# Threshold search by counting, attention inside the second scan, and projection products between the prompt indexer's products

**Profiler page.** The page is one execution under the profiler, slowest core; times in us unless marked ns, Lnnn a source line. Parts: engine busy times, 40 slices in busy tenths (PEclk is TensorE's granted clock), DMA queues, the critical chain, the costliest instruction groups (busy, mean ns, idle before and its releaser), DMA issues.

```text
span 3623.8 us, 55150 instructions
## 1 busy us (share of the span) xinstructions
PE 3409.5 (94%) x21178; PEld 3079.1 (85%) x21178; DVE 1979.2 (55%) x2954; ACT 924.4 (26%) x1354; POOL 221.3 (6%) x235
## 2 busy tenths in 40 slices
PE   7999797889999999999989997978899999999999
PEld 5778676778899999999977785867788999999999
DVE  2169897841245554555422699978311455445553
ACT  1011301100034533333311203021100454333332
POOL 5030000030000000000041200000300000000000
PEclk9989899987999999999999898999889999999999
DMA  5433232352455555555453341423524555555554
GB/s 184 129 115 122 70 126 96 117 180 76 139 173 184 180 191 164 184 180 190 135 175 117 109 139 47 146 87 124 168 89 138 178 184 180 186 167 180 179 193 138
DMA packets 142189, 530.57 MB, mean 146 GB/s; under 512 B 19296, under 2 KB 20576, under 8 KB 141312
## 3 DMA queue, kind: packets, MB, share of 16 engines
q1 hardware_dynamic: 132512, 502.83, 42.1%
q0 software_dynamic: 9216, 25.18, 2.3%
q10 hardware_dynamic: 352, 1.11, 0.1%
HBM read 524.00 MB, written 5.05 MB: 146 GB/s over the span
## 4 chain that ended last, share of the span: by engine, by line
PE 37%; DVE 10%; issue 1%; POOL 1%; ACT 1%; DMA 0%; ACTq 0%; DVEq 0%; SPq 0%
PE main L397 8%; PE main L735 7%; PE main L737 7%; PE main L736 7%; PE main L708 3%; DVE tmp L1102 2%; PE main L421 2%; DVE best_pos L1159 1%; DVE score L1161 1%; DVE top L1157 1%; PE side L686 1%; DVE arena L1110 1%; PE side L497 1%; DVE arena L1135 0%; DVE arena L1111 0%
## 5 line engine op out<-in xcount | busy, mean ns | idle before, releaser
L1308 DVE TENSOR_TENSOR w_ffn_low<-ring,w_ffn_high 128x1024 fp32r<-128x1024 f32 (+1 forms) x480 | 638.5, 1331 | 484.2 <-ACT w_ffn_high L952 483.8
L397 PE MATMUL main<-xn,ring 128*128 128x264 f32 x3648 | 834.9, 392 | 7.6 <-DVE xn L979 7.1
L397 PEld LDWEIGHTS main<-xn,ring 128*128 128x128 f32 x3648 | 704.7, 194 | 135.5 <-issue 11.4
L735 PE MATMUL main<-x_ffn_high,w_ffn_high 128*128 128x264 f32 x2816 | 799.8, 284 | 2.1 <-issue 2.1
L736 PE MATMUL main<-x_ffn_low,w_ffn_high 128*128 128x264 f32 x2816 | 798.4, 284 | 0.0
L737 PE MATMUL main<-x_ffn_high,w_ffn_low 128*128 128x264 f32 x2816 | 798.0, 283 | 0.0
L952 ACT ACTIVATE w_ffn_high<-ring 128x1024 fp32r<-128x1024 f32 (+1 forms) x480 | 548.9, 1144 | 725.8 <-PE main L737 716.4
L735 PEld LDWEIGHTS main<-x_ffn_high,w_ffn_high 128*128 128x128 f32 x2816 | 531.0, 189 | 2.9 <-issue 2.9
L736 PEld LDWEIGHTS main<-x_ffn_low,w_ffn_high 128*128 128x128 f32 x2816 | 531.4, 189 | 0.0
L737 PEld LDWEIGHTS main<-x_ffn_high,w_ffn_low 128*128 128x128 f32 x2816 | 528.6, 188 | 0.0
L735 PE MATMUL main<-hidden_high,w_ffn_high 128*128 128x264 f32 x1408 | 401.7, 285 | 9.1 <-DVE hidden_low L1332 9.1
(11 more groups left out here) (261 smaller groups left out, 2661.7 us busy)
## 6 DMA issues: line engine op xcount, KB each, us to landing
ring<-in_w_up SPq DMA_DIRECT2D x352, 512.0 KB, 3.3
ring<-in_w_in SPq DMA_DIRECT2D x264, 512.0 KB, 3.3
ring<-in_w_down SPq DMA_DIRECT2D x128, 704.0 KB, 4.1
ring<-in_w_br SPq DMA_DIRECT2D x64, 512.0 KB, 3.3
ring<-in_w_out SPq DMA_DIRECT2D x64, 512.0 KB, 3.2
ring<-in_w_glu SPq DMA_DIRECT2D x16, 512.0 KB, 3.3
x<-in_x SPq DMA_DIRECT2D x1, 2112.0 KB, 8.5
out_x<-x SPq DMA_DIRECT2D x1, 2112.0 KB, 6.4
```

What stands on the lines that cost most here:

```text
L397: m = mm(main[seq % 4][:, 0:T], ring[:, slot, k * P:(k + 1) * P], moving(kk), start=kk == 0, stop=kk == chunks * kts - 1)
L735: mm(out, wfh[:, slot, w], high[:, kk, :], start=kk == 0, stop=False)
L1308: tt(wfl[:, s, 0:cols], ring[:, s, 0:cols], wfh[:, s, 0:cols].bitcast(F32), ALU.subtract).then_inc(low_ready, 1)
```

**Timings so far.**

| | before |
|---|---|
| time, median of 3 runs (range) | 3621.19 us (3620.53 to 3621.19) |
| time of the profiled execution | 3625.65 us |
| span of the profiled execution | 3623.8 us |
| mean granted TensorE clock | 0.955 of full |
| TensorE matmul busy | 3409.5 us (94%) |
| VectorE busy | 1979.2 us (55%) |
| ScalarE busy | 924.4 us (26%) |
| TensorE busy in 180 to 240 us | 57.67 of 60, granted clock 0.80 |
| in 420 to 480 us | 46.34 of 60, granted clock 0.77 |
| in 540 to 600 us | 47.41 of 60, granted clock 0.94 |
| in 720 to 780 us | 47.58 of 60, granted clock 0.89 |
| in 1020 to 1800 us (feed-forward) | 773.58 of 780, granted clock 1.00 |
| wait of TensorE for the list of rows of the sample's keys, both layers | 8.2 us |

**Task.**

```python
proj = xn @ w_in                       # 66 blocks of 128 columns: indexer queries and key, u, k, q, v, gates
# indexer, per query: 16 heads of 64
score = einsum(w_idx, relu(q_idx . k_idx_all)) * IDX_SCALE
top_val, top_idx = lax.top_k(score, topk)   # sample: 256 of 2049 keys; prompt: 64 of 256 keys
k_sel, v_sel = gather_kv(top_idx)           # sample: from the paged cache
o = softmax(q . k_sel * HEAD_DIM ** -0.5) @ v_sel
# beside it, a complex linear recurrence over the tokens (the scan), from u
_, _, h_re, h_im = lax.associative_scan(s5_combine, (aa_re, aa_im, bu_re, bu_im), axis=1)
y = h_re @ c_re - h_im @ c_im + d * u
```

**Modification.** Three things are put differently.

- The sample's scores are laid out as 128 partitions (one for each sequence and page) by 129 columns, and the 256th largest of each sequence is found bit by bit: VectorE counts the scores at or above a trial value on each partition, a product with a 0/1 matrix adds the counts of a sequence, and VectorE sets or drops the next bit. There are 32 such sums. Each stands after one unit of the projection on TensorE and in one turn (step) of the first scan on VectorE. A new stage (`pick`) after the scan settles ties, numbers the chosen keys and makes the cache rows with six wider products; the 32 searches by threes are gone.
- The second scan's 35 turns carry the prompt attention's VectorE work, one pair of head and query block in every second turn. Beside it TensorE has 30 units of projection, where it had 24 beside the scan and 18 beside the attention; six blocks are moved ahead, beside the first scan.
- The four K blocks are issued as pairs of products, one pair after each of the 32 products of the prompt's indexer, where they followed as a whole.

```diff
-                        if c == 1:
                             pe.wait_ge(wq_copied, 2)
-                        if c >= 2:
-                            pe.wait_ge(sc_copied, c - 1)
                         pe.wait_ge(dots_relu, c + 1)
-                        mm(side[3 if c % 2 == 0 else 0][0:NS, 0:n], ws[:], rdots[:, c % 2, 0:n], start=True, stop=True).then_inc(sc_ready, 1)
+                        for q in range(4 if c < 4 else 1):
+                            page = 4 * c + q if c < 4 else NPAGES - 1
+                            at = P - NS - NS * page
+                            out = side[3][:, 0:P] if c < 4 else side[3][:, P:NK]
+                            m = mm(out, wide_ws[:, at:at + P], rdots[:, c % 2, q * P:(q + 1) * P] if c < 4 else rdots[:, 0, 0:1],
+                                   start=c == 4 or page == 0, stop=c == 4 or page == NPAGES - 1)
+                        m.then_inc(sc_ready, 1)
...
-                    pe.wait_ge(sc_copied, 2)
...
                             pe.wait_ge(pi_relu, u - 1)
                         mm(side[u % 2][:, 0:(b + 1) * P], proj[r:r + ID, QI + h // 2, b * P:(b + 1) * P],
                            proj[r:r + ID, KI, 0:(b + 1) * P], start=True, stop=True).then_inc(pi_dots, 1)
-                    w_in_blocks(K, 4)
+                        w_in_pair(K + u // 8, 2 * (u % 8))
                     pe.wait_ge(pi_relu, 32)
                     sample_dots(2)
                     for c in range(3, 5):
                         sample_dots(c)
                         sample_scores(c - 1)
                     sample_scores(4)
-                    pe.wait_ge(sc_copied, 5)
                     w_in_blocks(K + 4, 4)
...
-                    w_in_blocks(26, 12)
+                    def counting(i, s):
+                        seq = 26 + s
+                        pe.wait_ge(bank_free[seq % 4], seq // 4 + 1 + i)
+                        for c in range(2):
+                            slot = (2 * seq + c) % 4
+                            pe.wait_ge(w_in[slot], ((2 * seq + c) // 4 + 1) * 16 + i * 32)
+                            for k in range(8):
+                                m = mm(main[seq % 4][:, 0:T], ring[:, slot, k * P:(k + 1) * P], xn[:, 8 * c + k, :],
+                                       start=c == 0 and k == 0, stop=c == 1 and k == 7)
+                            m.then_inc(units, 1)
+                            pe.wait_ge(count_ready, i * 8 + (2 * s + c + 1))
+                            mm(side[0][:, 0:1], same_seq, n_over, start=True, stop=True).then_inc(total_ready, 1)
+                    pe.wait_ge(bu_copied, 32)
+                    with pe.Fori(0, 4) as i:
+                        for s in range(4):
+                            counting(i, s)
+                    pe.wait_ge(ties_counted, 1)
+                    mm(side[0][:, 1:2], same_seq, n_above, start=True, stop=True)
+                    mm(side[0][:, 2:3], before_seq, n_equal, start=True, stop=True).then_inc(ties_placed, 1)
+                    w_in_unit(42, 0)
+                    pe.wait_ge(picked, 1)
+                    mm(side[0][:, 3:4], before_seq, prefix[:, P:NK], start=True, stop=True)
+                    mm(side[0][0:NS, 4:5], is_seq, above[:, P:NK], start=True, stop=True).then_inc(picks_placed, 1)
+                    w_in_unit(42, 1)
+                    pe.wait_ge(per_seq_ready, 1)
+                    for h in range(2):
+                        for g in range(3):
+                            n = min(3, NS - 3 * g)
+                            if h == 1:
+                                pe.wait_ge(spread_used, g + 1)
+                            mm(side[1 + g][:, 0:n * (NK + 1)], rank_of[:, h * P:(h + 1) * P],
+                               per_seq[:, 3 * g:3 * g + n, :].rearrange("p b n -> p (b n)"), start=True, stop=True).then_inc(spread_ready, 1)
+                        w_in_unit(43, h)
+                    pe.wait_ge(spread_used, 6)
                     for t in range(12):
-                        if t == 0:
-                            pe.wait_ge(bu_copied, 32)
                         if t >= 4:
                             pe.wait_ge(qstd_ready, t - 3)
                         pe.wait_ge(qsq_ready, t + 1)
                         mm(side[t % 4][:, 0:T], ones, sq[:, t % 2, :], start=True, stop=True).then_inc(qsum_ready, 1)
                         if t % 3 == 2:
-                            w_in_blocks(38 + t // 3, 1)
+                            w_in_blocks(44 + t // 3, 1)
...
                         m.then_inc(kvn_ready, 1)
-                    w_in_blocks(42, 12)
...
                     for u in range(2 * NH + 2):
                         if u < 2 * NH:
                             logits(u)
+                        for j in range(attend_units(u), attend_units(u + 1)):
+                            w_in_unit(48 + j // 2, j % 2)
                         if 1 <= u <= 2 * NH:
                             turn_probs(u - 1)
                         if u >= 2:
                             weigh(u - 2)
-                        w_in_unit(54 + u // 2, u % 2)
...
-                    pe.wait_ge(sel_ready, 1)
-                    for h in range(2):
-                        m = nc.tensor.transpose(side[0][:, h * NS:(h + 1) * NS], sel[:, h * P:(h + 1) * P], ident[0:NS, 0:NS])
-                    m.then_inc(selt_ready, 1)
-                    pe.wait_ge(gix_ready, 1)
...
-                    evac_proj(K, 4)
+                        if u % 8 == 1 and u > 8:
+                            evac_one(K + u // 8 - 1)
+                    evac_one(K + 3)
+                    act.drain().then_inc(proj_copied, 4)
                     for c in range(2, 5):
                         sample_index(c)
-                        sample_copy(c)
+                    act.wait_ge(sc_ready, 5)
+                    af(score, side[3][:, 0:NK], ACT.Copy, scale=IDX_SCALE).then_inc(sc_copied, 1)
                     evac_proj(K + 4, 4)
                     def bu(half):
...
-                        if u % 2 == 1:
-                            evac_gates(54 + u // 2, 1)
+                        for j in range(attend_units(u), attend_units(u + 1)):
+                            if j % 2 == 1:
+                                evac_gates(48 + j // 2, 1)
...
-                    tt(ws[:], side[0][:, 32:40], own, ALU.mult).then_inc(ws_ready, 1)
+                    tt(wide_ws[:, P - NS:P], side[0][:, 32:40], own, ALU.mult).then_inc(ws_ready, 1)
...
+                    def count_at(values, bound):
+                        tsc(counted, values, bound, 0.0, ALU.is_ge, ALU.add, accum_out=n_over).then_inc(count_ready, 1)
+                    def bisect(n):
+                        if n >= 32:
+                            return
+                        dve.wait_ge(total_ready, n + 1)
+                        total = side[0][:, 0:1]
+                        if n == 0:
...
+                        else:
+                            bit = 1 << (31 - n)
+                            st.link(tsc(refused, total, target, float(bit), ALU.is_lt, ALU.mult))
+                            st.link(stt(trial, refused, bit >> 1, trial, ALU.bitwise_or, ALU.bitwise_xor))
+                        if n < 31:
+                            count_at(signed, trial.bitcast(F32))
...
+                    def pick():
+                        st.link(tt(tau, trial.bitcast(F32), sign, ALU.mult))
+                        st.mark(tsc(above, score, tau, 0.0, ALU.is_gt, ALU.add, accum_out=n_above))
+                        st.link(tsc(equal, score, tau, 0.0, ALU.is_equal, ALU.add, accum_out=n_equal))
+                        dve.sem_inc(ties_counted, 1)
+                        st.link(v.tensor_tensor_scan(prefix, ones[:, 0:1].to_broadcast([P, NK]), equal, 0.0, ALU.mult, ALU.add))
...
+                        st.link(tsc(rank_of, ranks, by_rank[:, NK - 1:NK], None, ALU.is_lt))
+                        st.link(stt(rank_of, ranks, seg_first, rank_of, ALU.is_ge, ALU.mult))
+                        dve.sem_inc(per_seq_ready, 1)
+                        for h in range(2):
+                            for g in range(3):
+                                n = min(3, NS - 3 * g)
+                                dve.wait_ge(spread_ready, 3 * h + g + 1)
+                                got = side[1 + g][:, 0:n * (NK + 1)].rearrange("p (b n) -> p b n", n=NK + 1)
+                                st.link(tsc(below[:, 0:n, :], got, rank[:, h:h + 1], None, ALU.is_le))
+                                st.link(v.tensor_reduce(sel_col[:, 0:n], below[:, 0:n, 0:NK], AX.X, ALU.add))
+                                st.link(tsc(sel_col[:, 0:n], sel_col[:, 0:n], float(PAGE - 1), rowoff[:, 0:1], ALU.min, ALU.add))
+                                st.link(tt(gix[:, h, 3 * g:3 * g + n].unsqueeze(2), sel_col[:, 0:n].unsqueeze(2), got[:, :, NK:NK + 1], ALU.add))
+                                dve.sem_inc(spread_used, 1)
...
+                    def scan(half, between=None):
...
```

(130 more changed lines are left out.)

88 lines of the change are left out of this document (21 added, 67 removed).

**Forecast.** TensorE's projection units were taken as the bound, so only time between them could go: 63 us gained a layer, less three additions of 8, net 39, 78 in all, and a few more for clock; forecast 3540 us, range 3505 to 3580.

**After the run.** New time over old: 0.982, so faster.

The changed kernel takes 3557.86 us (median of 8 runs, 3552.88 to 3559.96), the kernel before 3621.01 us (8 runs, 3618.93 to 3631.0). The ratio is 0.982, with a 95% interval of 0.981 to 0.9831: 63 us faster. The profiled execution of after took 3553.97 us (span 3552.2).

What follows compares the result with a forecast made beforehand.

Steps and rivals of the forecast that it cites:

- rotary step: Before the rotary step: TensorE's 9.4 us wait for VectorE's four search rounds goes, 10 us less per layer.
- case for a slower kernel: Unhidden round trips of 64 counts and 32 attention steps cost about 190 us; half gives 3640 us; chance of slower 0.05.
- counting doesn't stall TensorE: First scan: a turn of 2.6 us plus 0.8 for a count stays under TensorE's unit and sum, 3.8 us.
- the search's stage: First scan and pick, added per layer: 32 sums 8 us, TensorE standing at the scan's end 8, pick 8.
- scan's tail: First scan's last four turns have no unit beside them: TensorE stands about 11 us instead of 3, 8 us added.
- second scan and attention: Second scan with attention: 189 us become 129, six moved blocks cost 43 elsewhere, so 17 us less per layer.
- the gather: After the GLU: keys fetched at once, so waits for keys (10 us) and their rows (4) go, 14 us per layer.
- the pairs between the indexer's products: Indexer: projection pairs cover the round trip through ScalarE and VectorE, 14 us less per layer.
- The hoped-for clock: Filled stretches: a few more us gained if the clock, 0.8 in the indexer's stage, stays up.
- the norm and GLU stages: Norm and GLU stages: without searches between their steps, 8 us less per layer.

**Why the prediction was right, and where its terms were off.**

**The main cause of the 63 us.** TensorE does its products in the same busy time (3409.5 us before, 3411.6 after); the gain is idle and slow time between them, 214.3 us of idle time before and 140.6 after, taken out at three places of each layer, less what the new search adds. In the first layer: attention inside the second scan -24.1 us, keys gathered early -21.5, rotary step -8.1, counting and pick +22.4, the rest -6 (2.5 of it ahead of the first changed product). No part does it alone. On one chip, with the K blocks left whole, the kernel before took 3623.7 us, the search by counting alone 3660.6, the attention's move alone 3595.5, and both 3553.9. Counting needs units of projection beside it, and the move brings six blocks there: with both the first scan's stage is 31 us a layer shorter than the two parts alone add up to. The move in turn fills VectorE's second scan, so the old search (32 rounds of 7.1 us a layer) must be done elsewhere, where TensorE waits for it: one more round ahead of the branch blocks cost 8.2 us a layer, and counting takes that away.

**Right: what bounds the kernel.** The forecast took the units of the projection as fixed, and summed only what stands between them; that is what moved. It gave 3540 us, measured was 3557.86, within its range of 3505 to 3580; it forecast 81 us of gain and 63 came. (Its case for a slower kernel, half of 190 us lost, comes to 3635 us and not to its 3640; nothing rests on that.)

**Right: counting doesn't stall TensorE.** The forecast had a turn of the scan with its count stay under a unit and a sum, 3.8 us. Measured: 3.79 us from sum to sum, with VectorE waiting and TensorE not. Where a count had no unit beside it, with the search put in alone, the turn took 3.06 us and TensorE was idle for 2.5 of them. It put the search's stage at +24 us a layer (sums 8, scan's tail 8, pick 8); measured +22.4, of which the 32 sums, 0.225 each, are 7.2, the wait for the scan's tail 7.1 (10.4 instead of 3.3), and the pick stage 7.6 beyond its four units.

**Right in kind, too small: second scan and attention.** 129 us were forecast for this stage, 122.35 measured. The 30 units take 107 as forecast; the attention's products need 15, not 22. The gain was 24.1, not 17, and 122.25 us with the attention's move alone: it doesn't need the new search. Nor does the search's removal bring it: with the new search alone the stage stayed at 188.4 us.

**Right in kind, too small: the gather.** With the new search the chosen keys are known much sooner and can be fetched early. The forecast counted the waits for them alone, 14 us, and these 14.1 us went. A further 7.4 came with the clock: before, the stage's mean granted clock was 0.77, a mix of 1.2 and 2.4 GHz, and behind a wait of 2.8 us a unit of projection took 6.67 us instead of 3.81; now the clock is 0.91, and the products take 48.8 us of TensorE instead of 56.2.

**Wrong: the pairs between the indexer's products, 14 us a layer forecast.** The stage went from 63.4 to 59.5 us, and with the K blocks issued as a whole again the kernel took 3553.9 us, no more than with the pairs (3557.9): they bring nothing. The stage was 60.1 us then, and the 3.3 us that are left stand with the sample scores, which no longer wait for copies. The step that failed is the price of a product: the 32 indexer products were priced by their columns alone, a third of a microsecond each, and the projection products as if nothing came between them. So one indexer product of 128 columns and two projection products would take 1.11 us; measured is 1.50 us a round, and 1.71 instead of 1.32 with 256 columns. 32 rounds with 0.39 us more come to 12.5 us a layer, nearly the whole 14. (The forecast's own rows give less: the indexer's products lasted 22 us, from 183.8 to 205.8, and 32 at a third of a microsecond are 10.7, which leaves 11; the K blocks behind them were 2 us slower than at full clock.) The hoped-for clock did come, 1.00 in this stage with the pairs and 0.67 beside the indexer's products without them, but the dearer rounds used it up.

The indexer products use 64 of the array's 128 rows. A weight load that is hidden among products on all rows isn't hidden at a turn to 64 rows or back: the indexer product takes 0.41 us instead of 0.22, and the projection products behind it 0.20 us more. With two indexer products and then four of the projection, the kernel took 3532.1 us, 21.9 less: half the turns, and the second 64-row product, on the other half of the rows, adds only 0.02 us. The Trainium skill has both in "TensorEngine Tiling (Array Packing)", Key Properties: changing the tiling mode drains TensorE, and different tiles can load weights and multiply in parallel. The traces agree, with 0.20 us behind a turn and 0.43 us for two products against 0.41 for one; the drain itself stands in no row. The likely rival, that the round trip through ScalarE and VectorE set the pace, would have left the time as it was.

**Wrong: 8 us for the norm and GLU stages.** Without the search's pieces between VectorE's steps these stages were to gain 8 us; they gained 1.1 (norm +0.3, GLU and branch -1.4). In the norm stage TensorE waits for ScalarE, before and after, which squares, loads a table (1.28 us) and takes roots; the search's pieces stood in time that VectorE had free. The forecast took VectorE's being full for its being waited for.

These misses nearly cancel: pairs and norm with GLU gained 10 and 7 us a layer less than forecast, attention and gather 7 and 7.5 more. The first layer's sum came to -37.3 us where -39 were forecast. What bounds the kernel was understood; that the total came out so near is in part luck. The profiled executions are 71.6 us apart, the medians 63; executions of one kernel spread over 7 us and more (3552.9 to 3560.0 after), so these 8 us aren't assigned to a stage.

**What to carry to other kernels.**

Ask of each serial chain what the bounding engine has beside it: a count next to a unit of products cost TensorE 0.22 us, and 3 us where no unit was left to stand beside it. A change that loses alone can gain together with another, so try two such changes each alone and both together before judging either. Where small products use part of the array's rows, put those on different rows next to each other and turn to full-row products as seldom as the dependences allow; interleaving them one by one can cost all that it hides. A wait removed in a sparse stage can be worth more than its length, since the clock of what follows comes back as well; but a fuller clock is no gain by itself, as the pairs show.

**What the runs showed of the hardware that wasn't expected.**

- Turning from a 64-row product to 128-row ones: 0.20 us more for the group behind it (1.09 us for two products of 264 columns, 1.97 for four; by the units, 3.56 us for eight, two are 0.89). The weight loads start with their products at a turn, and 0.22 us ahead of them among products on all rows.
- Two 64-row products on the two halves of the rows: 0.43 us for 128 columns, one 0.41; 0.63 for 256 columns, one 0.62.
- A product of one column between two units, all of 128 rows, adds 0.22 us (3.79 us from sum to sum, where a unit is 3.56), as much as one of 128 columns does, and about half of what the turn to 64 rows and back costs (0.39).
- With the K blocks whole, 26 us with the sparse indexer products have a mean granted clock of 0.67, and the 128 records behind them take 30.9 us, 2.2 more than the 28.7 at full clock. So the sparse stage costs something once more after it ends.
